# A hybrid decoder block: the b/a projection in two passes over one stationary tile, and the output projection with stationary activations

## The chip, the core and the metric

The kernel runs on one core of a Trainium2 chip. The metric is the device time of one execution in microseconds (us); several executions are timed and the median counts. TensorE appears in the profile as PE (matmuls) and PEld (loads of the stationary operand), VectorE as DVE, ScalarE as ACT, GpSimd as POOL, SyncE as SP.

## What is computed

One layer over 16 learned meta tokens and 512 positions of width 2048, all in float32:

```python
xn = rmsnorm(h, norm_w)
proj = xn @ w_in              # u, z_pool, q, k, v, z_dn, b (16), a (16), gate_pool, gate_dn
beta = sigmoid(b); g = -exp(A_log) * softplus(a + dt_bias)
y_pool = pooling mixer(u) * silu(z_pool)
y_dn = gated delta rule(q, k, v, beta, g), rmsnorm, * silu(z_dn)
merged = sigmoid(gate_pool) * (y_pool @ w_pool_out) + sigmoid(gate_dn) * (y_dn @ w_dn_out)
h = h + merged @ w_o
return rmsnorm(h[:, 16:], final_norm_w)
```

The two places of the change are the 32 columns b and a of `proj`, and the last two lines: `merged @ w_o` (512 x 2048 by 2048 x 2048), the residual and the final norm.

## The kernel before

Every large product is made of three matmuls. Each float32 operand is split into a high part in a reduced format (F32R; ACT copies it) and a low part (DVE subtracts the high part from the value), and high x high, high x low and low x high are accumulated in PSUM. The contraction has 16 tiles of 128 (`KT`, the k tiles), and `product` at L515 records all of these matmuls, so they are told apart by their tiles.

The stages in order: x is normed, transposed and split; then windows of the input projection, with the pooling branch and the delta rule interleaved between the matmuls (moving operand `xh`, `xl`, stationary `wh`, `wl`); then stage B, the two branch projections and the merge (moving `yh`, `yl`); then stage C, the output projection (moving `mh`, `ml`). Each engine has its own program, written by hand; semaphores order them. ACT and DVE split weights two windows ahead of PE, SP loads raw weights of 1 MB ahead of that.

**b/a.** In the first window pair `table_steps` multiplies x by the 32 columns: high and low parts lie in two zeroed tiles `wbh` and `wbl`, 16 k tiles x 3 terms x 2 halves of 264 tokens (`HALF`), into banks `pg[0]` and `pg[1]`. DVE copies rows 0 to 47 to `ba`, and five transposes turn them to token-major (L580, L581).

**Stage C.** `window_c` keeps a 128 x 128 piece of `w_o` stationary and moves 512 tokens; 48 matmuls give one tile of 128 output columns by 512 tokens in one bank of `pj`. ACT copies it to `ot`, and `back` transposes it in four pieces to `pg[0]`, so that DVE can add x (`residual`), ACT can sum squares and DVE can multiply by the norm weight (`weigh`). There are 16 such column tiles. PE's program puts each `back` between two windows of 24 matmuls, one or two windows after the tile it turns; the last `back` stands after all matmuls. When the last column tile is there, DVE sums the squares of all four token tiles, ACT takes the root, DVE and ACT scale `res`, and SP issues eight stores of 512 KB. PE waits in `window_c` for `loc` (the low splits) and `c_evac`, and in `back` for `c_evac` and `c_ssq`.

Of the kernel before, what the change touches and what calls it, by code (L numbers as in the profile page):

```python
# [71 lines left out]
NGATE = 2 * D // CW  # L72
NCP = CP_GATE0 + NGATE

# [7 lines left out]
CZERO = CONES + P  # L82
# [12 lines left out]
def constants():  # L95

    import numpy as np

    c = np.zeros((P, NCOLS), np.float32)
    c[:, CI:CI + P] = np.eye(P)  # L100
    s = np.arange(P)
    c[:, CUP:CUP + C] = np.where(s[:, None] <= s[None], 0.0, NEG)
    c[:, CU:CU + P] = s[:, None] <= s[None]
    c[:, CONES:CONES + P] = 1.0
    c[:, CODD] = s // BS % 2
    c[:, CEPS] = EPS
    return c
# [9 lines left out]
def build(nc, x, meta_tokens, norm_w, w_in, conv_w, A_log, dt_bias, pool_mix, pool_scale, dn_norm_w,  # L117
# [8 lines left out]
    with outer:  # L126
# [47 lines left out]
        def layout(number):  # L174
# [54 lines left out]
        sums = lay.tensor("sums", [2, P])  # L229
# [20 lines left out]
        wbh = lay.tensor("wbh", [KT, P], F32R)  # L250
        wbl = lay.tensor("wbl", [KT, P], F32R)
# [10 lines left out]
        ot = lay.tensor("ot", [SEQ])  # L262
# [12 lines left out]
        xres = lay.tensor("xres", [4, D])  # L275
# [6 lines left out]
        bwh, bwl, cwh, cwl = wh, wl, wh, wl  # L282
        rawc = [rawb[:, 0], rawb[:, 1], rawb[:, 2], rawc3[:, :, :]]
        spare = table[:, :, :, :].rearrange("p a k n -> p (a k n)")
        ssp = spare[:, 0:4 * KT].rearrange("p (n k) -> p n k", n=4)
        fin = spare[:, 4 * KT:4 * KT + 12].rearrange("p (a n) -> p a n", a=3)
# [4 lines left out]
        banks = [pj[0][:, 0, :], pj[0][:, 1, :], pj[1][:, 0, :], pj[1][:, 1, :]]  # L291

# [46 lines left out]
        hic, loc, pec, c_evac, c_tr, res_done = sem("hic"), sem("loc"), sem("pec"), sem("c_evac"), sem("c_tr"), sem("res_done")  # L339
        xres_loaded, xrest_loaded, fnw_loaded, c_ssq = sem("xres_loaded"), sem("xrest_loaded"), sem("fnw_loaded"), sem("c_ssq")  # L340
        weighed, fin_last = sem("weighed"), sem("fin_last")
        fin_sum, fin_sqrt, fin_rstd, fin_done, out_stored = (
            sem("fin_sum"), sem("fin_sqrt"), sem("fin_rstd"), sem("fin_done"), sem("out_stored"))
# [68 lines left out]
        def _(sp):  # L412
# [16 lines left out]
            sp.dma_start(sums[:, :, :], consts[:, CU:CU + 2 * P].rearrange("p (i c) -> p i c", i=2)).then_inc(ba_loaded, 16)  # L429
# [47 lines left out]
            def load_c(cp, par, first):  # L477
                for h in range(2):
                    slot = 2 * par + h
                    if first:  # L480
                        if slot < 3:

                            sp.wait_ge(lob, 24 * (D // CW) + 4 * slot - 8)
                        else:
                            sp.wait_ge(peb, 6 * (D // CW))
                    else:
                        need(sp, loc, 16 * cp + 4 * h - 20)
                    sp.dma_start(rawc[slot],
                                 w_o[0, h * UK * P:(h + 1) * UK * P, bass.ds(cp * CW, CW)].rearrange("(k p) c -> p k c", p=P)
                                 ).then_inc(rawc_loaded[slot], 16)  # L490

            load_c(0, 0, True)
            load_c(1, 1, True)
            x_rows = x[0].rearrange("(n p) d -> p n d", p=P)
            sp.dma_start(xres[:, :, 0:CW], x_rows[:, :, 0:CW]).then_inc(xres_loaded, 16)
            sp.dma_start(xres[:, :, CW:D], x_rows[:, :, CW:D]).then_inc(xrest_loaded, 16)
            sp.dma_start(fnw[:, :], final_norm_w.unsqueeze(0).broadcast_to([P, D])).then_inc(fnw_loaded, 16)
            with sp.Fori(1, D // CW // 2) as i:
                load_c(2 * i, 0, False)
                load_c(2 * i + 1, 1, False)  # L500
            for n in (0, 3, 1, 2):
                for hf in range(2):
                    if n == 3:
                        sp.wait_ge(fin_last, hf + 1)
                    else:
                        sp.wait_ge(fin_done, 2 * n + hf + 1)
                    sp.dma_start(out[0, n * P:(n + 1) * P, hf * 1024:(hf + 1) * 1024],
                                 res[:, n, hf * 1024:(hf + 1) * 1024]).then_inc(out_stored, 16)
# [4 lines left out]
        def _(pe):  # L513
# [52 lines left out]
            def table_steps(cp, j, q):  # L566

                if (cp, j, q) == (0, 1, 3):

                    pe.wait_ge(ba_lo, 2)  # L570
                    for kt in range(KT):
                        for w, xx, first, last in ((wbh, xh, True, False), (wbh, xl, False, False), (wbl, xh, False, True)):
                            for i in range(2):
                                mm = product(pg[i][:, 0:HALF], w[:, kt, :], xx[:, kt, i * HALF:(i + 1) * HALF],
                                             first and kt == 0, last and kt == KT - 1)
                    mm.then_inc(ba_mm, 1)
                if (cp, j, q) == (0, 3, 0):
                    pe.wait_ge(ba_row, 4)
                    for n in range(NCH):
# [236 lines left out]
            def back(count):  # L816

                pe.wait_ge(c_evac, count)
                need(pe, c_ssq, 4 * (count - 1))
                for n in range(4):  # L820
# [967 lines left out]
```

## Time and profile before

| | us |
|---|---|
| median of 3 runs | 2000.94 (2000.26 to 2001.14) |
| profiled execution | 2000.11 |
| its span | 1998.5 |
| PE busy in it | 1958.5 |
| PEld, DVE, ACT, POOL busy | 1736.5, 927.0, 738.6, 80.1 |

The span is the time from the first to the last event of one execution. Busy times of PE overlap, since a matmul starts before the one in front has ended; the pace of PE is read from the distance between two starts. The chain of waits goes back from the last instruction and names at each step what released it. The clock column of the stretches is the granted share of 2.4 GHz: 1.00 is 2.4 GHz, 0.50 is 1.2 GHz.

### The profile page before, as it was taken

To read this page: it belongs to the slowest core of one execution; us is meant where nothing else is said; L and a number is where in the kernel's file an instruction comes from. 1 tells how busy PE (TensorE), PEld (TensorE's weight loads), DVE (VectorE), ACT (ScalarE), POOL (GpSimd) and SP (SyncE) were. 2 spreads that over 40 slices of the span, in tenths; PEclk is the share of its full clock that TensorE was granted. 3 is DMA by queue.
4 is the path that set the end of the run, shared out by engine and by line. 5 is a ranking of instruction groups with operands and counts; after the bars stand their busy time and mean duration, and the time that the engine had idled before them with its cause. 6 is when DMAs were issued, how large, how long until landed. Compare 5 with 4: busy or idle time off the path is not lost.

```text
span 1998.5 us, 36313 instructions
## 1 busy us (share of the span) xinstructions
PE 1958.5 (98%) x13820; PEld 1736.5 (87%) x13820; DVE 927.0 (46%) x2373; ACT 738.6 (37%) x2211; POOL 80.1 (4%) x106
## 2 busy tenths in 40 slices
PE   6999999999999999999999999999999999999996
PEld 5888899999999999999999988788888888888885
DVE  6233443655556565555656544322225444343332
ACT  5322223435353443535344353323235222233332
POOL 4000000000000000000000000000000000000000
PEclk8999999999999999999999999999999999999998
DMA  6133342333233343323324332343363534335322
GB/s 220 54 101 100 100 134 91 109 106 90 75 118 88 97 110 106 89 76 118 88 89 118 101 106 88 124 143 112 105 225 116 158 115 137 117 125 212 105 63 84
DMA packets 229493, 225.64 MB, mean 113 GB/s; under 512 B 33665, under 2 KB 214874, under 8 KB 228714
## 3 DMA queue, kind: packets, MB, share of 16 engines
q1 hardware_dynamic: 167090, 180.10, 27.7%
q10 hardware_dynamic: 55944, 22.63, 4.5%
q0 software_dynamic: 6336, 21.08, 3.4%
q8 instruction: 100, 1.64, 0.4%
q14 instruction: 23, 0.19, 0.0%
HBM read 199.58 MB, written 25.30 MB: 113 GB/s over the span
## 4 chain that ended last, share of the span: by engine, by line
PE 96%; ACT 1%; DVE 1%; issue 0%; POOL 0%; DMA 0%; ACTq 0%; DVEq 0%; SPq 0%
PE pj L515 86%; PE pg L515 7%; PE pt L515 2%; PE pt L662 1%; PE pg L764 0%; POOL xl L1711 0%; PE pg L821 0%; ACT xsquare L895 0%; DVE fst L1238 0%; DVE res L1691 0%; DMA xt<-in_meta_tokens 0%; DVE xl L1244 0%; ACT wh L862 0%; ACT xh L862 0%; ACT L1195 0%
## 5 line engine op out<-in xcount | busy, mean ns | idle before, releaser
L515 PE MATMUL pj<-xh,wh 128*128 128x264 f32 (+2 forms) x2688 | 737.0, 328 | 3.2 <-DVE wl L1213 3.2
L515 PE MATMUL pj<-xl,wh 128*128 128x264 f32 (+2 forms) x2688 | 717.5, 321 | 0.0
L515 PE MATMUL pj<-xh,wl 128*128 128x264 f32 (+2 forms) x2688 | 716.1, 321 | 0.0
L1213 DVE TENSOR_TENSOR wl<-raw,wh 128x256 fp32r<-128x256 f32 x896 | 344.9, 423 | 611.4 <-ACT wh L862 609.3
L515 PEld LDWEIGHTS pj<-xh,wh 128*128 128x128 f32 x2688 | 446.3, 189 | 48.0 <-DVE wl L1213 3.6
L515 PEld LDWEIGHTS pj<-xh,wl 128*128 128x128 f32 x2688 | 446.6, 189 | 38.2
L515 PEld LDWEIGHTS pj<-xl,wh 128*128 128x128 f32 x2688 | 446.1, 188 | 37.8 <-issue 1.0
L862 ACT ACTIVATE wh<-raw 128x256 fp32r<-128x256 f32 x896 | 306.4, 407 | 63.6 <-issue 43.9
L862 ACT ACTIVATE wh<-rawb 128x256 fp32r<-128x256 f32 x288 | 97.8, 406 | 182.2 <-PE pj L515 181.2
L515 PE MATMUL pj<-yh,wh 128*128 128x512 f32 x384 | 149.4, 389 | 0.0
L515 PE MATMUL pj<-yl,wh 128*128 128x512 f32 x384 | 149.4, 389 | 0.0
L515 PE MATMUL pj<-yh,wl 128*128 128x512 f32 x384 | 149.4, 389 | 0.0
L1562 DVE TENSOR_TENSOR wl<-rawb,wh 128x256 fp32r<-128x256 f32 x192 | 69.6, 420 | 92.2 <-ACT wh L862 92.2
L1379 DVE SCALAR_TENSOR_TENSOR stg<-xin,convcur,stg 128x528 f32<-128x528 f32 x144 | 109.9, 763 | 0.2
L515 PE MATMUL pj<-mh,wh 128*128 128x512 f32 x256 | 101.0, 394 | 0.0
L515 PE MATMUL pj<-mh,wl 128*128 128x512 f32 x256 | 99.8, 390 | 0.0
L515 PE MATMUL pj<-ml,wh 128*128 128x512 f32 x256 | 99.7, 390 | 0.0
L1058 ACT ACTIVATE stg<-pj 128x512 f32<-128x512 f32 x32 | 19.2, 598 | 192.3 <-PE pj L515 192.3
L862 ACT ACTIVATE xin<-pj 128x528 f32<-128x528 f32 (+1 forms) x48 | 29.2, 608 | 165.0 <-PE pj L515 135.9
L515 PEld LDWEIGHTS pj<-yl,wh 128*128 128x128 f32 x384 | 72.1, 188 | 15.1
L515 PEld LDWEIGHTS pj<-yh,wl 128*128 128x128 f32 x384 | 72.1, 188 | 14.9
L515 PEld LDWEIGHTS pj<-yh,wh 128*128 128x128 f32 x384 | 72.1, 188 | 14.9
(209 smaller groups left out, 1581.3 us busy)
## 6 DMA issues: line engine op xcount, KB each, us to landing
raw<-in_w_in SPq DMA_DIRECT2D x112, 1024.0 KB, 5.7
rawb<-in_w_dn_out SPq DMA_DIRECT2D x16, 1024.0 KB, 6.3
rawb<-in_w_o SPq DMA_DIRECT2D x12, 1024.0 KB, 5.5
gates_scratch<-stg ACTq DMA_DIRECT2D x32, 256.0 KB, 2.1
rawb<-in_w_pool_out SPq DMA_DIRECT2D x8, 1024.0 KB, 5.5
gst<-gates_scratch POOLq DMA_DIRECT2D x32, 256.0 KB, 3.0
yraw<-branch_scratch SPq DMA_DIRECT2D x1, 5632.0 KB, 22.2
xt<-in_x SPq DMA_DIRECT2D x4, 1024.0 KB, 6.4
```

What stands on the lines that cost most here:

```text
L515: return pe.matmul(dst, lhs, rhs, start=start, stop=stop)
L662: mm = pe.transpose(pt[rows, i * P:(i + 1) * P], src, ident)
L862: return act.activation(dst, src, ACT.Copy)
L1058: act.activation(gates_sb[c], pj[c][:, 0, :], ACT.Sigmoid).then_inc(proj_evac, 1)
L1213: tt(wl[:, j, 2 * q:2 * q + 2, :], raw[:, 2 * par + h, 2 * q:2 * q + 2, c * P:(c + 1) * P], wh[:, j, 2 * q:2 * q + 2, :].bitcast(F32), ALU ...
L1379: dve.scalar_tensor_tensor(acc, xin[:, src_tap:src_tap + T], w, acc, ALU.mult, ALU.add).then_inc(conv_step, 1)
L1562: tt(bwl[:, u, 2 * q:2 * q + 2, :], rawb[:, u, 2 * q:2 * q + 2, c * P:(c + 1) * P], bwh[:, u, 2 * q:2 * q + 2, :].bitcast(F32), ALU.subtra ...
```

## The change

**b/a.** High and low parts share one tile `wb`: columns 0 to 47 high, 64 to 111 low. Each k tile now takes two terms, `xh` and `xl`, against that tile, so the two halves of the output's rows are the products with the high and with the low part. DVE copies rows 0 to 111, and five products with a selection matrix (a third block of `sums`, loaded with 64 KB more) add the two parts and turn them to token-major in one.

**Stage C.** The activations become stationary and the weights move. The output is cut into 4 blocks of 512 columns (`CB`); in a block each k tile serves 4 token tiles by 3 terms, into 4 banks, and the blocks use the banks of `pg`/`pt` and of `pj` in turn. The result has tokens on the partitions, so `ot`, the evacuation and `back` are gone; `residual` adds a bank to x, which is loaded into `res` itself. The split weights are 16 slices of 512 columns, 8 in `wh`/`wl`, 8 in the new `cwh1`/`cwl1`, each refilled when PE has done with it (`pec`). The last block runs one token tile after the other, with sums of squares, root, scaling and two stores for each. PE's loop over column pairs becomes straight code of 768 matmuls. Lines taken out that the listing above shows are left out below.

```diff
+CB = 512
+NCB = D // CB
...
+    c[0:48, CSEL:CSEL + 48] = np.eye(48)
+    c[64:112, CSEL:CSEL + 48] = np.eye(48)
...
-        wbh = lay.tensor("wbh", [KT, P], F32R)
-        wbl = lay.tensor("wbl", [KT, P], F32R)
+        wb = lay.tensor("wb", [KT, P], F32R)
...
-        xres = lay.tensor("xres", [4, D])
+        cwh1 = lay.tensor("cwh1", [UK, CB], F32R)
+        cwl1 = lay.tensor("cwl1", [UK, CB], F32R)
...
+        bwh, bwl = wh, wl
+        rawc = [raw_slot.rearrange("p k c -> p (k c)").rearrange("p (k c) -> p k c", c=CB)
+                for raw_slot in (rawb[:, 0], rawb[:, 1], rawb[:, 2], rawc3[:, :, :])]
+        def cw_slices(first, second):
+            low = first[:, :, :, :].rearrange("p a k c -> p (a k c)")
+            return [low[:, k * CB:(k + 1) * CB] for k in range(UK)] + [second[:, k, :] for k in range(UK)]
+        cwh, cwl = cw_slices(wh, cwh1), cw_slices(wl, cwl1)
...
+        cbanks = [[bank[:, :] for bank in (pg[0], pg[1], pg[2], pt)], banks]
...
-            sp.dma_start(sums[:, :, :], consts[:, CU:CU + 2 * P].rearrange("p (i c) -> p i c", i=2)).then_inc(ba_loaded, 16)
+            sp.dma_start(sums[:, :, :], consts[:, CU:CU + 3 * P].rearrange("p (i c) -> p i c", i=3)).then_inc(ba_loaded, 16)
...
+            def load_c(u):
+                if u < 3:
+                    sp.wait_ge(lob, 24 * (D // CW) + 4 * u - 8)
+                elif u == 3:
+                    sp.wait_ge(peb, 6 * (D // CW))
+                else:
+                    sp.wait_ge(loc, 4 * (u - 4) + 4)
+                blk, part = u // 4, u % 4
+                sp.dma_start(rawc[u % 4],
+                             w_o[0, part * 4 * P:(part + 1) * 4 * P, blk * CB:(blk + 1) * CB].rearrange("(k p) c -> p k c", p=P)
+                             ).then_inc(rawc_loaded[u % 4], 16)
+            for u in range(6):
+                load_c(u)
...
+            for i in range(2):
+                sp.dma_start(res[:, :, i * 1024:(i + 1) * 1024], x_rows[:, :, i * 1024:(i + 1) * 1024]).then_inc(res_loaded, 16)
...
+            for u in range(6, 4 * NCB):
+                load_c(u)
+            for n in range(4):
+                sp.wait_ge(scaled_low, n + 1)
+                sp.dma_start(out[0, n * P:(n + 1) * P, 0:1024], res[:, n, 0:1024]).then_inc(out_stored, 16)
+                sp.wait_ge(scaled_high, 2 * n + 2)
+                sp.dma_start(out[0, n * P:(n + 1) * P, 1024:D], res[:, n, 1024:D]).then_inc(out_stored, 16)
...
-                        for w, xx, first, last in ((wbh, xh, True, False), (wbh, xl, False, False), (wbl, xh, False, True)):
+                        for xx, first in ((xh, True), (xl, False)):
                             for i in range(2):
-                                mm = product(pg[i][:, 0:HALF], w[:, kt, :], xx[:, kt, i * HALF:(i + 1) * HALF],
-                                             first and kt == 0, last and kt == KT - 1)
+                                mm = product(pg[i][:, 0:HALF], wb[:, kt, :], xx[:, kt, i * HALF:(i + 1) * HALF],
+                                             first and kt == 0, not first and kt == KT - 1)
...
+                    sel = sums[0:112, 2, 0:48]
                     for n in range(NCH):
-                        mm = pe.transpose(pg[2][:, 48 * n:48 * (n + 1)], ba[0:48, tokens(n)], cst[0:48, CI:CI + 48])
-                    mm = pe.transpose(pg[2][0:META, 48 * NCH:48 * (NCH + 1)], ba[0:48, 0:META], cst[0:48, CI:CI + 48])
+                        mm = product(pg[2][:, 48 * n:48 * (n + 1)], ba[0:112, tokens(n)], sel, True, True)
+                    mm = product(pg[2][0:META, 48 * NCH:48 * (NCH + 1)], ba[0:112, 0:META], sel, True, True)
...
+            def tile_terms(blk, kt, n):
+                own = slice(n * P, (n + 1) * P)
+                for m, w, one, last in ((mhs, cwh, True, False), (mhs, cwl, False, False), (mls, cwh, False, True)):
+                    mm = product(cbanks[blk % 2][n], m[kt][:, own], w[kt], one and kt == 0, last and kt == KT - 1)
+                return mm
+            for blk in range(NCB - 1):
+                if blk == 1:
+                    pe.wait_ge(mg_done, KT)
+                if blk > 1:
+                    pe.wait_ge(res_done, 4 * (blk - 1))
+                for kt in range(KT):
+                    if blk == 0:
                         pe.wait_ge(m_lo, kt + 1)
...
+                    pe.wait_ge(loc, KT * blk + kt + 1)
+                    for n in range(4):
+                        mm = tile_terms(blk, kt, n)
+                    mm.then_inc(pec, 1)
+            for n in range(4):
+                pe.wait_ge(res_done, 4 * (NCB - 3) + n + 1)
+                for kt in range(KT):
+                    if n == 0:
+                        pe.wait_ge(loc, KT * (NCB - 1) + kt + 1)
+                    mm = tile_terms(NCB - 1, kt, n)
+                mm.then_inc(c_done, 1)
...
+            def split_c(blk, kt):
+                if kt % 4 == 0:
+                    act.wait_ge(rawc_loaded[kt // 4], 16 * blk + 16)
+                if blk > 0:
+                    act.wait_ge(pec, KT * (blk - 1) + kt + 1)
+                elif kt < 6:
+                    act.wait_ge(peb, 6 * (D // CW) - 2 + kt // 2)
+                elif kt < UK:
+                    act.wait_ge(mg_done, KT)
+                else:
+                    act.wait_ge(peb, 6 * (D // CW))
+                copy(cwh[kt], rawc[kt // 4][:, kt % 4, :]).then_inc(hic, 1)
...
+            def squares(blk, n):
+                act.wait_ge(res_done, 4 * blk + n + 1)
+                act.activation(cbanks[blk % 2][n], res[:, n, blk * CB:(blk + 1) * CB], ACT.Square,
+                               accum_out=ssp[:, n, blk:blk + 1]).then_inc(c_ssq, 1)
+            for kt in range(4, KT):
+                split_c(0, kt)
+            for blk in range(1, NCB):
+                for kt in range(KT):
+                    split_c(blk, kt)
+                if blk == NCB - 1:
+                    act.activation(spare[:, 80:81], eps, ACT.Sqrt)
                 for n in range(4):
...
+                    squares(blk - 1, n)
+            for n in range(4):
+                squares(NCB - 1, n)
+                act.wait_ge(fin_sum, n + 1)
+                act.activation(fin[:, 1, n:n + 1], fin[:, 0, n:n + 1], ACT.Sqrt, bias=eps, scale=1.0 / D).then_inc(fin_sqrt, 1)
+                act.wait_ge(fin_rstd, n + 1)
+                act.wait_ge(weighed, 4 * (NCB - 1))
+                act.activation(res[:, n, 0:1024], res[:, n, 0:1024], ACT.Copy, scale=fin[:, 2, n:n + 1]).then_inc(scaled_low, 1)
...
-                        dve.tensor_copy(ba[0:48, i * HALF:(i + 1) * HALF], pg[i][0:48, 0:HALF]).then_inc(ba_row, 1)
+                        dve.tensor_copy(ba[0:112, i * HALF:(i + 1) * HALF], pg[i][0:112, 0:HALF]).then_inc(ba_row, 1)
...
+            def residual(blk, n):
+                if blk < NCB - 1:
+                    dve.wait_ge(pec, KT * (blk + 1))
+                else:
+                    dve.wait_ge(c_done, n + 1)
+                dve.wait_ge(res_loaded, 32)
+                part = res[:, n, blk * CB:(blk + 1) * CB]
+                tt(part, part, cbanks[blk % 2][n], ALU.add).then_inc(res_done, 1)
+            def weigh(blk, n):
+                dve.wait_ge(c_ssq, 4 * blk + n + 1)
+                dve.wait_ge(fnw_loaded, 16)
+                cols = slice(blk * CB, (blk + 1) * CB)
+                tt(res[:, n, cols], res[:, n, cols], fnw[:, cols], ALU.mult).then_inc(weighed, 1)
+            for kt in range(4, KT):
+                split_c(0, kt)
+            for blk in range(1, NCB):
+                for kt in range(KT):
+                    split_c(blk, kt)
+                for n in range(4):
+                    residual(blk - 1, n)
+                for n in range(4):
+                    weigh(blk - 1, n)
+            last = slice((NCB - 1) * CB, D)
+            for n in range(4):
+                residual(NCB - 1, n)
+                dve.wait_ge(c_ssq, 4 * (NCB - 1) + n + 1)
+                dve.tensor_reduce(fin[:, 0, n:n + 1], ssp[:, n, :], AX_X, ALU.add).then_inc(fin_sum, 1)
+                dve.wait_ge(fin_sqrt, n + 1)
+                dve.reciprocal(fin[:, 2, n:n + 1], fin[:, 1, n:n + 1]).then_inc(fin_rstd, 1)
+                dve.wait_ge(fin_rstd, n + 1)
+                dve.wait_ge(weighed, 4 * (NCB - 1))
+                dve.scalar_tensor_tensor(res[:, n, last], res[:, n, last], fin[:, 2, n:n + 1], fnw[:, last],
+                                         ALU.mult, ALU.mult).then_inc(scaled_high, 1)
+                dve.tensor_scalar(res[:, n, 1024:last.start], res[:, n, 1024:last.start], fin[:, 2, n:n + 1], None,
+                                  ALU.mult).then_inc(scaled_high, 1)
...
-            pool.memset(wbh[:, :, :].bitcast(F32), 0.0).then_inc(ba_zero, 1)
-            pool.memset(wbl[:, :, :].bitcast(F32), 0.0).then_inc(ba_zero, 1)
+            pool.memset(wb[:, :, :].bitcast(F32), 0.0).then_inc(ba_zero, 1)
```

In TensorE's program, at the first `back` of the loop in stage C (`pj0`, `pg0` are PSUM banks, `ot` the evacuated tile), before:

```order
L515 MATMUL pj0<-mh0,wh 128x512
L515 MATMUL pj0<-ml,wh 128x512
L515 MATMUL pj0<-mh0,wl 128x512
L821 MATMUL pg0<-cst,ot 128x128 [waits c_ssq,c_evac]
L821 MATMUL pg0<-cst,ot 128x128 x3
L515 MATMUL pj0<-mh1,wh 128x512 [waits loc]
L515 MATMUL pj0<-ml,wh 128x512
L515 MATMUL pj0<-mh1,wl 128x512
```

And the first k tile of stage C in the change, behind the branch that closes stage B's loop:

```order
L815 COMPARE_AND_BRANCH
L521 MATMUL pg0<-wh,mh0 128x512 [waits loc,m_lo]
L521 MATMUL pg0<-wl,mh0 128x512
L521 MATMUL pg0<-wh,ml 128x512
L521 MATMUL pg1<-wh,mh0 128x512
L521 MATMUL pg1<-wl,mh0 128x512
L521 MATMUL pg1<-wh,ml 128x512
L521 MATMUL pg2<-wh,mh0 128x512
L521 MATMUL pg2<-wl,mh0 128x512
L521 MATMUL pg2<-wh,ml 128x512
L521 MATMUL pt<-wh,mh0 128x512
L521 MATMUL pt<-wl,mh0 128x512
```

The transposes are gone from between the matmuls; the operands have changed sides, and the bank changes after every third matmul.

The end of VectorE's program before (`table` holds the sums and factors of the final norm):

```order
L1657 TENSOR_TENSOR res<-pg0,xres 128x4x128 [waits c_tr]
L1648 TENSOR_TENSOR res<-res,fnw 128x4x128 [waits c_ssq]
L1684 TENSOR_REDUCE table<-table 128x4
L1686 RECIPROCAL table<-table 128x4 [waits fin_sqrt]
L1691 TENSOR_SCALAR res<-res,table 128x1024 [waits fin_rstd]
L1691 TENSOR_SCALAR res<-res,table 128x1024 x5
```

And of the change, the last of the four token tiles (`c_done` counts tiles that PE has finished):

```order
L1629 TENSOR_TENSOR res<-res,pj1 128x512 [waits res_loaded,c_done]
L1651 TENSOR_REDUCE table<-table 128x1 [waits c_ssq]
L1653 RECIPROCAL table<-table 128x1 [waits fin_sqrt]
L1656 SCALAR_TENSOR_TENSOR res<-res,table,fnw 128x512 [waits weighed,fin_rstd]
L1658 TENSOR_SCALAR res<-res,table 128x512
```

What stood once for all 512 tokens now stands four times, each time behind the matmuls of one token tile.

## Rows read from the trace of the kernel before

**Rows 1.** The page: its span, and busy time of each engine (share, instructions)

```profile
span 1998.5 us, 36313 instructions
...
PE 1958.5 (98%) x13820; PEld 1736.5 (87%) x13820; DVE 927.0 (46%) x2373; ACT 738.6 (37%) x2211; POOL 80.1 (4%) x106
```

**Rows 2.** The list of waits of PE: us in total, times, longest

```profile
PE pj L515 <- DVE wl L1213: 3.2, 1, 3.2
```

**Rows 3.** The chain that ended last, stage C: start us, us, what

```profile
1952.65 10.92 PE pj L515 x48
1964.00 10.92 PE pj L515 x48
```

**Rows 4.** The timeline in stage C: start us, us, engine, line, operation, tiles

```profile
1799.47 0.39 PE L515 MATMUL pj<-mh,wh 128*128 128x512 f32 x1
...
1802.38 0.69 DVE L1601 TENSOR_TENSOR ml<-merged,mh 128x512 fp32r<-128x512 f32 x1 [0.70 <-ACT mh L862]
...
1807.63 0.39 PE L515 MATMUL pj<-mh,wh 128*128 128x512 f32 x1
...
1815.57 0.39 PE L515 MATMUL pj<-mh,wl 128*128 128x512 f32 x1
```

**Rows 5.** The timeline of the end, from PE's last large matmul to the stores

```profile
1980.44 0.39 PE L515 MATMUL pj<-mh,wl 128*128 128x512 f32 x1
1980.87 0.60 ACT L862 ACTIVATE ot<-pj 128x512 f32<-128x512 f32 x1 [3.46 <-PE pj L515]
...
1982.21 0.69 DVE L1657 TENSOR_TENSOR res<-pg,xres 128x512 f32<-128x512 f32 x1 [4.08 <-PE pg L821]
...
1982.94 0.28 ACT L1171 ACTIVATE pt<-res 128x128 f32<-128x128 f32 x1
...
1984.03 0.19 ACT L1171 ACTIVATION_READ_ACCUMULATOR pt<-res 128x1 f32 x1
...
1984.85 0.21 DVE L1684 TENSOR_REDUCE table<-table 128x4 f32<-128x64 f32 x1
...
1985.64 2.19 ACT L1203 ACTIVATE res<-res,table 128x1024 f32<-128x1024 f32 x2 [0.24 <-DVE table L1686]
...
1986.42 7.91 SPq L507 DMA_DIRECT2D out<-res  x8
```

**Rows 6.** The tile res: duration ns min/median/max, first and last start

```profile
L507 SPq DMA_DIRECT2D out<-res x8: 362/1193/1217, 1986.4 to 1993.1; - x8
L1691 DVE TENSOR_SCALAR res<-res,table x6: 747/751/753, 1985.6 to 1989.0; 128x1024 f32<-128x1024 f32 x6
...
DMA to landing us min/median/max: 2.7/4.9/5.0
```

**Rows 7.** The chain that ended last, around b/a and in a delta step

```profile
48.63 11.69 PE pg L515 x96
...
67.64 0.38 PE pg L580 x4
...
938.42 1.78 PE pg L515 x16
```

**Rows 8.** Three stretches: us, then each engine's busy us, PEclk, DMA share, GB/s

```profile
36.20:38.40 2.20, 2.20 (x12) 2.20 (x11) 2.20 (x4) 2.20 (x9) 2.20 (x3) 0.50 0.00 0
40.00:60.00 20.00, 20.00 (x166) 20.00 (x166) 4.65 (x16) 3.06 (x9) 1.97 (x2) 1.00 0.37 119
1800.00:1820.00 20.00, 20.00 (x92) 16.55 (x91) 8.37 (x21) 7.42 (x26) 0.00 (x0) 1.00 0.98 367
```

**Rows 9.** The timeline of PE in the gate windows, two matmuls of 512 columns

```profile
1499.66 0.40 PE L515 MATMUL pj<-xl,wh 128*128 128x512 f32 x1
...
1502.90 0.40 PE L515 MATMUL pj<-xh,wh 128*128 128x512 f32 x1
```

**Rows 10.** The timeline of PE near the start, pairs of 264 columns

```profile
37.10 0.64 PE L515 MATMUL pj<-xh,wl 128*128 128x264 f32 x2
37.54 0.64 PE L515 MATMUL pj<-xh,wh 128*128 128x264 f32 x2
```

More of the change, by code:

```diff
@@ L475, in _ @@
                 load_b(jp, False)
[L477 to L490, printed above, removed]
@@ L814, in _ @@
             mls = [ml[:, k, :] for k in range(KT)]
[L816 to L820, printed above, removed]
-                    mm = pe.transpose(pg[0][:, n * P:(n + 1) * P], ot[:, n * P:(n + 1) * P], ident)
-                mm.then_inc(c_tr, 1)
-            def window_c(cp, c, h, first):
-                pe.wait_ge(loc, 16 * cp + 8 * c + 4 * h + 4)
-                if h == 0:
-                    if first:
-                        pe.wait_ge(mg_done, KT - 1 + c)
-                    else:
-                        need(pe, c_evac, 2 * cp + c - 1)
-                for k in range(UK):
-                    kt = h * UK + k
-                    if first and c == 0:
-                        pe.wait_ge(m_lo, kt + 1)
-                    for w, yy, one, last in ((cwh, mhs, True, False), (cwh, mls, False, False), (cwl, mhs, False, True)):
-                        mm = product(pj[c][:, 0, :], w[:, 2 * c + h, k, :], yy[kt], one and kt == 0, last and kt == KT - 1)
-                mm.then_inc(pec, 1)
@@ L839, in pair_c @@
-            def pair_c(cp, first):
-                for j in range(4):
-                    window_c(cp, j // 2, j % 2, first)
-                    if j == 0 and not first:
-                        back(2 * cp)
-                    if j == 2:
-                        back(2 * cp + 1)
-            pair_c(0, True)
-            pair_c(1, False)
-            with pe.Fori(1, D // CW // 2) as i:
-                pair_c(2 * i, False)
-                pair_c(2 * i + 1, False)
-            back(2 * (D // CW))
+            def tile_terms(blk, kt, n):
[3 more added lines that the diff above has]
+                return mm
@@ L1660, in pair_c @@
-            def pair_c(cp, par, first, last=False):
-                for j in range(4):
-                    for q in range(4):
-                        if not (last and j >= 2):
-                            split_c(*target(cp, par, j), q)
-                        if q == 3 and j == 0 and not first:
-                            residual(2 * cp)
-                        if q == 3 and j == 2:
-                            residual(2 * cp + 1)
-                        if q == 3 and j == 1 and not first:
-                            weigh(2 * cp)
-                        if q == 3 and j == 3:
-                            weigh(2 * cp + 1)
```

142 lines of the change are left out of this document (23 added, 119 removed).

## The prediction

> **What bounds the kernel now.** I read the page's first block, then the waits of TensorE, then the chain that ended last, and then the timeline of the two places the change touches. The page shows PE busy for 1958.5 us of a span of 1998.5 [rows 1]. That number is not enough, since matmuls overlap, so I looked at what PE waits for: one wait of 3.2 us on a weight split is listed, the first one of the kernel, and none later [rows 2]. So once the first window runs PE sets the pace, and an instruction taken from PE shortens the span by its own time, unless the work that feeds PE is then late. In the output projection (stage C) the chain is PE alone: 48 matmuls in 10.92 us, then the next 48 start 11.35 us after the first [rows 3]. The missing 0.43 us are the four transposes `back` at L821. At the end PE is no longer the bound: the last matmul starts at 1980.44 and the span ends at 1998.5, so 18.06 us are a serial tail [rows 1, 5].
>
> **The stream of stage C.** Both kernels run 768 matmuls of 512 columns there. Before, the first starts at 1799.47 and the last at 1980.44 [rows 4, 5], which is 180.97 us. Inside an undisturbed piece 36 matmuls lie between 1807.63 and 1815.57 [rows 4], 35 steps of 0.2269 us; 767 such steps are 174.0 us. So the 15 groups of transposes inside the stream (the sixteenth lies in the tail) cost 7.0 us. The change has none: what PE computes has tokens on the partitions, as `res` wants it. Take **−7.0** (lower bound 15 x 0.43 = 6.5). What may replace them:
>
> - The feed. PE now waits per k tile for a split of 512 columns. In block 0 the tiles 0 to 3 are split while the last window of stage B runs, as two quarter windows were before, and they hold 48 matmuls, 10.9 us. Tile 4 comes behind the last high and low part of `merged`; the low part started 2.9 us after the first matmul of C [rows 4], and one ACT copy (0.60 [rows 5]) and one DVE operation of 512 columns (0.69 [rows 5]) follow. So it is ready about 5 us after the start, with 6 us to spare, and from then on ACT and DVE need 0.6 and 0.7 us per tile where PE takes 12 x 0.227 = 2.7. In later blocks a slice is refilled as soon as PE has left it, 15 tiles or 41 us ahead of its next use. At a block's turn four residuals and four squares stand between the splits, about 4 x 0.69 + 4 x 0.79 = 6 us on two engines: again inside the 41 us. The last block runs through all 16 tiles in one token tile, 0.68 us each, but its splits were made during block 2 except the last, which has 10 us. Cost nothing; without the cover it would be 6 us per turn.
> - The loads. x goes into `res` (4 MB), the norm row and four weight loads are queued on SP around the start of C. The window 1800 to 1820 moved 367 GB/s with PE busy for 20.00 of 20.00 us [rows 8], and the residuals need x only 43 us after the start. On SP the loads of x stand behind a weight load that waits for the low split of tile 7, some 8 us after the start; that leaves 35 us for about 8 MB, 22 us at that rate. Cost nothing.
> - The three accumulations per bank, then the next bank. No row has 512 columns with such a rotation. The nearest are the b/a matmuls, 264 columns, alternating between two banks at every matmul: 11.69 us for 96, 0.1218 each [rows 7]. The extra over the bare columns is of the same size there (264 columns at 2.4 GHz are 0.110) as in stage C without rotation (0.2133 of 0.2269). So I take 0, up to +3 us (256 changes of bank by 0.012).
>
> **The b/a projection.** 96 matmuls become 64; PE is the chain there: 32 x 0.1218 = **−3.9**. The window 40 to 60 has PE busy for all of its 20.00 us [rows 8], and no wait on a split follows, so what comes behind slides forward. Its five transposes (four of them 0.38 us [rows 7]) become five full-precision products with a selection matrix. A full-precision product leaves two matmul records in this trace: the eight products of 128 columns in a step of the delta rule stand as 16, in 1.78 us [rows 7], 0.11 each. Ten of these bound the five at 1.1 us; the lower bound is that they cost what the transposes cost. I take **+0.5** (0 to +0.7), nearer to the products. One of POOL's two zero fills falls away; DVE waited for both before it split b/a, but PE takes b/a up only after two windows: nothing.
>
> **The tail.** Before: evacuation to `ot`, four transposes, residual, squares, `weigh`, sums for all four token tiles, and only then eight scalings and eight stores. The first store is issued at 1986.42 [rows 5]; stores land 2.7 us after issue when alone and 5.0 in a row, the last is issued at 1993.1 [rows 6] and so lands near 1998.1. That is 1.28 us for each 512 KB, and the stores set the end. After: three token tiles are finished 33, 22 and 11 us ahead, and one is left. Its steps, from the start of the last matmul: result readable +0.43 (1980.44 to 1980.87), residual 0.69, hand-over 0.04, square of 512 columns 0.60 (as the copy of 512) plus accumulator read 0.19, hand-over 0.04, from the sum to the start of the scaling 0.79 (1984.85 to 1985.64), ACT scaling 1024 columns 1.14 (half of 2.19 plus start-up; DVE's two pieces, 0.69 and some 0.4, are as long), store issue 0.03, landing 2.7, the second store 1.28, end 0.4 [rows 5, 6]. The sum is 8.3 us against 18.06: **−9.7**. Bounds: −7.5 if each of the two stores takes the 5.0 us of a queue, −11.0 if the second lands with the first.
>
> **Sum.** −7.0 − 3.9 + 0.5 − 9.7 = −20.1. The profiled execution took 2000.11 us, 1.6 more than its span, so 1980.0 for it; the median of the runs shown is 0.83 higher, 2000.94, and I put the forecast beside that: **1980.8 us**.
>
> **Rivals.**
> *The pace of the x stages (A).* Matmuls of the same size with x as the moving operand step at 0.2314: 14 steps from 1499.66 to 1502.90 [rows 9]. The trace doesn't show why; there x lies in rows of 528 columns, here weights lie in rows of 512 like the m tiles, which step at 0.2269. If the weights as moving operand went at the slower pace, 768 x 0.0045 = 3.5 us come back: 1984.3; half of it if only the slices in `cwh1` and `cwl1`, which are newly placed, do.
> *The early gain is given back (B).* If the windows behind b/a then wait for splits or loads, 3.4 us return: 1984.2. Against it: no such wait exists in the list now [rows 2].
> *Slower (C).* PE's clock falls while it changes banks. At the start of the kernel the granted clock was 0.50, 1.2 GHz, right after PE had waited, and a pair of 264 columns then stepped 0.44 us [rows 8, 10] against 2 x 0.1218 at a granted clock of 1.00. Stage C's matmul would take 0.2269 x 0.44 / 0.2436 = 0.410, 0.183 more. The change is slower than before from 20.1 / 0.183 = 110 such matmuls on, one in seven; if half of stage C ran so, 1980.8 + 384 x 0.183 = 2051. Against it: b/a and the windows beside it alternate banks at every matmul at a granted clock of 1.00 [rows 8], and the new stream has fewer pauses than the old one. The Trainium skill, "TensorE: Matmul & The Clock Gate", section "A second HAM failure mode: psum-queue depth-cycling", reports a kernel that cycled through PSUM banks, had small idle gaps between its groups and moved between the two clock levels; by that rule C would decide. The trace agrees with neither its gaps nor its clock in the 40 to 60 window.
> *The tail is as long as before (D).* If the stores of three tiles were not out early: 1990.5. The steps wait per token tile, so I see no cause.
>
> **How the numbers follow.** Forecast 0.82, A 0.08, B 0.04, C 0.03, D 0.02, and 0.01 for an end within 0.2% of before. 0.2% (4 us) is about what a measurement of this kernel can tell from no change. The forecast's own bounds: best 7.0 + 3.9 + 11.0 − 0 = 21.9, so 1979.0, and 1978.2 if the runs come out as far below as the profiled one did; worst 6.5 + 3.9 − 0.7 − 3 + 7.5 = 14.2, so 1986.7. The range takes in A and B and nearly all of that: **1978 to 1986.5**. Faster: forecast, A, B, D, 0.96; same 0.01; slower 0.03.
>
> **What would show it.** Chain of waits: stage C one PE piece, matmul steps of 0.227, about 174 us from first to last start, no L821. b/a piece 7.8 us, 64 matmuls. Timeline: after PE's last matmul one residual, one square, one scaling, two stores, about 8.3 us. Wrong if waits of PE on `wl`, `cwl` or `res` appear in stage C, if its granted clock is below 1.00, if the step is 0.231, or if the list of waits gains one on DVE behind b/a.

## The result, and the profile after

The changed kernel takes **1974.97 us** (1974.61 to 1976.0) against 2000.6 in the same comparison: ratio 0.9873, 95% interval 0.9856 to 0.989. Faster was right, but the forecast was 1980.8, and the time lies 3 us below the low end of the range. The profiled execution took 1974.61 us; its span is 1972.7, which is 25.8 less than before [rows 1].

The page of the changed kernel, and the whole list of what PE waits for (us in total, times, longest):

```profile
span 1972.7 us, 35647 instructions
...
PE 1943.8 (99%) x13729; PEld 1725.5 (87%) x13729; DVE 921.4 (47%) x2313; ACT 721.3 (37%) x2040; POOL 78.4 (4%) x105
```

```profile
PE pt L553 <- DMA prow<-in_dn_norm_w: 8.4, 1, 8.4
PE pj L565 <- DVE fst L1218: 6.5, 3, 3.3
PE pj L521 <- DVE wl L1193: 3.2, 1, 3.2
PE pj L565 <- DVE xt L1231: 2.1, 1, 2.1
PE pg L772 <- DVE oo L1506: 0.5, 1, 0.5
PE pt L670 <- ACT vtok L982: 0.4, 1, 0.4
```

Nothing in it belongs to stage C: no wait on `cwl`, `ml` or `res`. The granted clock there is 1.00 (columns as in rows 8):

```profile
1795.00:1960.00 165.00, 165.00 (x729) 136.62 (x729) 59.90 (x98) 50.24 (x96) 0.00 (x0) 1.00 0.34 126
```

The four terms of the sum are read from the rows that follow. The chain that ended last (start us, us, what) has the b/a piece and two of stage C's blocks:

```profile
48.83 7.81 PE pg L521 x64
...
1834.41 43.52 PE pj L521 x192
...
1921.45 43.53 PE pj L521 x192
```

The timeline of PE at the selection products, then at the start of stage C:

```profile
63.80 1.18 PE L521 MATMUL pg<-sums,ba 112*128 112x48 f32 x10
64.91 0.51 PE L521 MATMUL pj<-xh,wh 128*128 128x264 f32 x2
```

```profile
1790.73 0.39 PE L521 MATMUL pg<-wh,mh 128*128 128x512 f32 x1
1790.96 0.39 PE L521 MATMUL pg<-wl,mh 128*128 128x512 f32 x1
1791.19 0.39 PE L521 MATMUL pg<-wh,ml 128*128 128x512 f32 x1
1791.41 0.39 PE L521 MATMUL pg<-wh,mh 128*128 128x512 f32 x1
```

And the end, from the last matmul to the last store's issue (all engines):

```profile
1964.59 0.39 PE L521 MATMUL pj<-cwh,ml 128*128 128x512 f32 x1
1965.01 0.69 DVE L1629 TENSOR_TENSOR res<-res,pj 128x512 f32<-128x512 f32 x1 [7.54 <-PE pj L521]
1965.73 0.60 ACT L1165 ACTIVATE pj<-res 128x512 f32<-128x512 f32 x1 [8.25 <-DVE res L1629]
...
1967.20 1.15 ACT L1183 ACTIVATE res<-res,table 128x1024 f32<-128x1024 f32 x1 [0.23 <-DVE table L1653]
...
1968.38 0.33 SPq L512 DMA_DIRECT2D out<-res  x1
1968.76 0.43 SPq L514 DMA_DIRECT2D out<-res  x1
```

| stretch | before | after | measured | in the sum |
|---|---|---|---|---|
| start to the first b/a matmul | 48.63 | 48.83 | +0.2 | 0 |
| b/a matmuls [rows 7] | 11.69 | 7.81 | -3.9 | -3.9 |
| stage C, first to last matmul [rows 4, 5] | 180.97 | 173.86 | -7.1 | -7.0 |
| tail [rows 1, 5] | 18.06 | 8.1 | -9.9 | -9.7 |
| from the end of b/a to stage C | 1739.15 | 1734.09 | **-5.1** | +0.5 |
| span | 1998.5 | 1972.7 | -25.8 | -20.1 |

The fifth row holds the miss (its times: 60.32 to 1799.47 before, 56.64 to 1790.73 after). The selection products are in it: from their start to the next large matmul 64.91 - 63.80 = 1.11 us, against 0.43 for the transposes, +0.7. So 5.7 us were gained in a stretch where the change touches nothing else.

**Where they went.** Laid side by side matmul by matmul, the two traces keep their distance through nearly all large matmuls, and the changed kernel gains 0.2 to 0.9 us once in each of the seven passes of the delta-rule loop, 4.6 us together, always at a burst of tiny products `pg<-tm,mk` (16 full-precision ones, two records each). Another 0.9 comes at a burst `pg<-st,dec` behind the loop, and the rest in small steps. The timeline of PE in one pass, before:

```profile
744.07 0.69 PE L515 MATMUL pg<-tm,mk 32*32 32x32 f32 x31
745.04 0.18 PE L515 MATMUL pg<-tm,mk 32*32 32x32 f32 x1 [0.28 <-issue]
745.26 0.59 PE L515 MATMUL pt<-kvm,st 16*16 16x128 f32 x4
745.78 0.51 PE L515 MATMUL pj<-xh,wh 128*128 128x264 f32 x2
```

and after:

```profile
739.34 0.62 PE L521 MATMUL pg<-tm,mk 32*32 32x32 f32 x27
739.77 0.27 PE L521 MATMUL pt<-kvm,st 16*16 16x128 f32 x1
739.78 0.26 PE L521 MATMUL pg<-tm,mk 32*32 32x32 f32 x5
739.88 0.48 PE L521 MATMUL pt<-kvm,st 16*16 16x128 f32 x3
740.30 0.52 PE L521 MATMUL pj<-xh,wh 128*128 128x264 f32 x2
```

From the burst's start to the next large matmul: 745.78 - 744.07 = 1.71 us before, 740.30 - 739.34 = 0.96 after. Over the seven passes it is 1.17 to 1.88 before and 0.96 to 1.01 after. Before, PE stops ahead of the burst's last record, and the releaser is "issue": it waits for nothing that another engine does. The list of waits of the kernel before had it all along:

```profile
PE pg L515 <- issue: 2.4, 6, 0.7
```

Five of the six lie at this burst and one at `pg<-st,dec`. The row understates the loss: it lists 2.4 us where the two traces differ by 5.5, and the passes at 510.97 and 627.42 lose 0.2 and 0.5 us without a listed wait.

The view of the DMA queues for 741 to 746 of the kernel before (40 slices of 0.125 us) shows what moved just then:

```profile
DMA  0000000006000000000000000000000000000000
...
q8 instruction: 1, 0.02, 1.6%
```

One packet of 16 KB of instructions starts at 742.2, and PE goes on at 745.04, 2.8 us later; at three other passes (resuming at 861.96, 978.96, 1095.79) and at `pg<-st,dec` (1209.58) the distance is 2.7 to 2.8 us, and at the first pass (395.09) 2.2. **Theory P**: PE's program is fetched in blocks, and where a block ends with many tiny matmuls PE is through it before the next one is there. The change takes 53 instructions out of PE's program ahead of the loop (a matmul record comes with a load, so it is two instructions, and a full-precision product four: 32 reduced-format matmuls fewer are 64, five transposes turned into products are 10 more, a wait 1 more), so the same burst lies elsewhere in its block. **Rival S**: the gain (5.4 us in the expectations below, which take the profiled execution, 1974.61, against the 1980.0 forecast for it) is work or waits that one of the two parts of the change saves by what it does. The Trainium skill, "Advanced Engine Details and Errata", section "ISA Cache", gives a line of 16 KB, 256 instructions. The packet's size agrees; the 256 is borne out by the runs below, in which 53 instructions fewer and 204 more, 257 apart, do the same.

### The profile page after: what moved, and what is told of

Same layout as the page of the kernel before. It is cut to its first block, busy times and chain, and to the rows that moved or that the text cites. A ratio compares the mean times of both kernels' runs of the same rounds, so it can differ in the third digit from the quotient of the medians.

```text
span 1972.7 us, 35647 instructions
## 1 busy us (share of the span) xinstructions
PE 1943.8 (99%) x13729; PEld 1725.5 (87%) x13729; DVE 921.4 (47%) x2313; ACT 721.3 (37%) x2040; POOL 78.4 (4%) x105
## 4 chain that ended last, share of the span: by engine, by line
PE 97%; ACT 1%; DVE 1%; issue 0%; POOL 0%; DMA 0%; ACTq 0%; SPq 0%; DVEq 0%
PE pj L521 82%; PE pg L521 10%; PE pt L521 3%; PE pt L670 1%; PE pg L772 0%; POOL xl L1679 0%; DVE fst L1218 0%; ACT xsquare L892 0%; DMA xt<-in_meta_tokens 0%; PE pj L565 0%; DVE xl L1224 0%; ACT wh L859 0%; DVE xt L1231 0%; ACT L1025 0%; ACT L1055 0%
## 5 line engine op out<-in xcount | busy, mean ns | idle before, releaser
L859 ACT ACTIVATE wh<-rawb 128x256 fp32r<-128x256 f32 (+1 forms) x224 | 85.1, 437 | 216.8 <-PE pj L521 194.2
L1010 ACT ACTIVATE oo<-pt,cur 128x128 f32<-128x128 f32 x64 | 20.1, 364 | 155.8 <-PE pt L521 155.8
L1565 DVE TENSOR_TENSOR gst<-gst,pj 128x512 f32<-128x512 f32 x32 | 20.6, 684 | 55.5 <-PE pj L521 55.5
L1718 POOL DMA_DIRECT2D branch_scratch<-zst x8 | 6.0, 745 | 910.2 <-DVE zst L1511 910.2
```

Of the source, the lines that this page charges most:

```text
L859: return act.activation(dst, src, ACT.Copy)
L1010: act.activation(oo[:, at, :], pt[:, h * HD:(h + 1) * HD], ACT.Copy, scale=cur[:, EG, at:at + 1]).then_inc(o_inter, 1)
L1565: tt(gst[c][:, i, :], gst[c][:, i, :], pj[c][:, i, :], ALU.mult).then_inc(mg_step, 1)
L1718: pool.dma_start(y_d[bass.ds(PW + CW * d, CW), :].rearrange("(h e) t -> e h t", e=P), zst[:, :, :]).then_inc(y_stored, 16)
```

## The experiments

### The two parts apart

The kernel before with the b/a part alone (stage C as it was), and with the stage C part alone (b/a as it was). In the first:

```diff
-                        for w, xx, first, last in ((wbh, xh, True, False), (wbh, xl, False, False), (wbl, xh, False, True)):
+                        for xx, first in ((xh, True), (xl, False)):
...
-                        mm = pe.transpose(pg[2][:, 48 * n:48 * (n + 1)], ba[0:48, tokens(n)], cst[0:48, CI:CI + 48])
+                        mm = product(pg[2][:, 48 * n:48 * (n + 1)], ba[0:112, tokens(n)], sel, True, True)
```

The second has all other lines of the change.

> Only the b/a change in the kernel before; stage C and the tail as they were. Theory P (the extra 5.4 us come from the place of TensorE's code: 53 instructions fewer ahead of the loop over the delta rule move the end of a block of fetched code out of a burst of small matmuls, so that PE no longer runs dry there once per pass): the shift is the same as in the change, so -3.3 us for b/a itself and -5.4 in the delta rule, 2000.6 - 8.7 = 1991.9. Theory S (the extra 5.4 us belong to stage C's new code or to the removal of its work on ACT, DVE and SP): -3.3 alone, 1997.3, and PE still lists waits put down to issue in the delta rule.

> Only stage C and the tail are changed; b/a as before, so TensorE's code ahead of the delta loop stands where it stood. Theory P: -7.1 (transposes) and -9.9 (tail), nothing in the delta rule: 2000.6 - 17.0 = 1983.6, with six waits put down to issue as before. Theory S: the 5.4 us are gained here too, 1978.2.

Measured, with 2001.5 us for the kernel before: b/a alone **1992.33** (ratio 0.9955, 0.9939 to 0.9972), stage C alone **1984.31** (0.9917, 0.9901 to 0.9934). So the unforecast gain comes with b/a, whose own work saves 3.2 (3.9 less 0.7) and whose kernel gains 9. In the list of waits of the kernel with stage C alone the old row is still there, and it is gone from the other:

```profile
PE pg L519 <- issue: 2.0, 6, 0.4
```

### Moving the code without changing the work

First with extra products between the windows, in `table_steps` ahead of the b/a transposes: 51 of them in the kernel before (204 instructions, which is 52 short of a block, so the burst's end falls where the change has it), and 13 in the changed kernel (52 instructions, which puts it back).

```diff
+                    for _ in range(51):
+                        product(pg[2][0:32, 0:16], sums[0:32, 0, 0:32], sums[0:32, 1, 0:16], True, True)
```

> The kernel before with 51 small products (32 rows, 16 columns, overwritten later) added once in the first windows: 204 more TensorE instructions, which puts the code of the loop at the same place within a block of 256 instructions as in the change. Theory P: some 1.5 us for the products and -5.4 in the delta rule, so work is added and the time falls: about 1996.7. Theory S or any theory in which code place does not matter: 2002.1.

> The changed kernel with 13 such products, 52 more TensorE instructions: the loop's code stands within one instruction of where it stood before the change. Theory P: the stalls of the kernel before come back, +5.4 and some 0.4 for the products: 1975.0 + 5.8 = 1980.8. Theory S: 1975.4.

Measured: **2001.66** (1.0003, 0.9993 to 1.0012) and **1982.76** (0.9913, 0.9896 to 0.993). The second has the stalls back, as P says, though it took 2 us more than P's 1980.8: matmul by matmul against the changed kernel it is 1.2 us late behind the added products, where 0.4 was expected, and 6.5 more at the start of stage C.

```profile
PE pt L521 <- issue: 3.6, 7, 0.6
...
PE pg L521 <- issue: 0.4, 1, 0.4
```

The first is a miss in the total. Its loop did lose the stall (matmul by matmul it catches up 5.2 us on the kernel before between the padding and stage C), but the padding cost 5: the timeline shows 3.4 us for the products themselves, and then pairs of 264 columns stepping 0.44 us, with a granted clock that averages 0.62 in 71.5 to 76 (columns as in rows 8).

```profile
67.71 3.40 PE L515 MATMUL pg<-sums 32*32 32x16 f32 x102
...
73.43 0.65 PE L515 MATMUL pj<-xh,wh 128*128 128x264 f32 x2
73.87 0.65 PE L515 MATMUL pj<-xl,wh 128*128 128x264 f32 x2
```

```profile
71.50:76.00 4.50, 4.50 (x25) 4.50 (x25) 1.98 (x11) 3.34 (x5) 0.00 (x0) 0.62 0.01 4
```

Then with increments of a semaphore that nothing waits for, laid into PE's three last waits before the first window, where PE is idle:

```diff
+                for _ in range((0, 0, 0, 68, 68)[i]):
+                    pe.sem_inc(pe_idle, 1)
                 pe.wait_ge(x_scaled, i + 1)
...
+            for _ in range(68):
+                pe.sem_inc(pe_idle, 1)
```

(18, 17 and 17 in the changed kernel.)

> The kernel before, with 204 semaphore increments on TensorE that nothing waits for, 68 in each of its three last waits before the first window (2.3 to 3.3 us of idle time each). They add no matmul and lie in idle time; they only move all the code behind them by 204 instructions, which puts the end of the burst of 32x32 products at the place that it has in the changed kernel (52 instructions earlier or 204 later is the same place within a block of 256). Theory P (the 5.4 us that the forecast lacked come from where the burst lies within the blocks in which TensorE's instructions are fetched): no wait on issue at the burst, 0.8 us less in each of seven passes of the delta loop, 2001.5 - 5.4 = 1996.1 us (1995 to 1998). Rival S (those 5.4 us are work or waits that the shorter b/a projection saves): 2001.5 us, and the burst as long as before.

> The changed kernel with 52 such semaphore increments in the same three waits, which puts the burst back at the place that it has in the kernel before. P: the waits on issue come back, 0.8 us in each of seven passes, 1975.0 + 5.4 = 1980.4 us (1979.5 to 1982). S: 1975.0 us.

Measured, with 2000.86 for the kernel before: **2010.14** (1.0046, 1.0029 to 1.0063) and **1980.7** (0.9896, 0.988 to 0.9913). The second hits P's 1980.4 with no work added in the loop, and its burst is stretched as in the kernel before, with the stop one record later, right behind the burst:

```profile
742.56 0.69 PE L522 MATMUL pg<-tm,mk 32*32 32x32 f32 x32
743.65 0.59 PE L522 MATMUL pt<-kvm,st 16*16 16x128 f32 x4 [0.39 <-issue]
744.17 0.52 PE L522 MATMUL pj<-xh,wh 128*128 128x264 f32 x2
```

The first missed because 68 increments take up to 9.7 us (0.14 each), far more than the idle time; the first window starts 14.9 us late. Its loop is short all the same.

```profile
PE pj L562 <- issue: 16.9, 2, 9.7
...
PE pj L516 <- issue: 6.9, 1, 6.9
```

So the last run of this kind takes the 51 products again, but 17 in each of the three waits:

```diff
+                for _ in range((0, 0, 0, 17, 17)[i]):
+                    product(pg[2][0:32, 0:16], cst[0:32, CI:CI + 32], cst[0:32, CI:CI + 16], True, True)
                 pe.wait_ge(x_scaled, i + 1)
```

> The kernel before, with 51 products of 32x32 by 32x16 from constants (204 instructions) on TensorE, 17 in each of its three last waits before the first window. The two earlier runs that moved the code of the kernel before by 204 instructions had padding that cost more than it moved: products in the middle of the projection cost 3.5 us and 1.5 more at a lower clock behind them, semaphore increments cost 14.9 us. Here a product takes 0.07 us at a granted clock of 1.00 and so about 0.14 at 0.50, 17 of them 2.3 us, and the three waits are 2.3, 3.0 and 3.3 us long, so the padding should cost under 1 us. P: no wait on issue at the burst, 4.5 to 5.4 us less in the delta loop, 1996 to 1997.5 us. S: 2001 to 2002 us, the loop as long as before.

Measured: **1994.99** against 2000.83 (0.9972, 0.9961 to 0.9983), 1 us below P's range. Fifty-one useless products make the kernel before 5.8 us faster. The timeline shows them inside the waits, which shrink, and the first window only 0.27 us later than before (35.41 against 35.14):

```profile
32.29 1.25 PE L515 MATMUL pg<-cst 32*32 32x16 f32 x34
35.41 0.55 PE L515 MATMUL pj<-xh,wh 128*128 128x264 f32 x2 [1.88 <-DVE wl L1218]
...
742.81 0.62 PE L515 MATMUL pg<-tm,mk 32*32 32x32 f32 x27
...
743.77 0.51 PE L515 MATMUL pj<-xh,wh 128*128 128x264 f32 x2
```

The burst takes 0.96 us, as in the changed kernel. All runs side by side; the pass is the mean distance between the starts of the same piece of the chain (30 matmuls, 5.63 us) over the six steps from pass to pass, the burst is the time from its start to the next large matmul in the seven passes, and the place is the end of the burst, counted in instructions along PE's program, modulo 256 (only its differences matter):

| kernel | place | pass, us | burst, us | listed issue wait |
|---|---|---|---|---|
| before | 197 | 116.78 | 1.17 to 1.88 | yes |
| stage C alone | 197 | 116.82 | 1.16 to 1.85 | yes |
| changed, 13 products | 196 | 116.97 | 1.61 to 1.84 | yes |
| changed, 52 increments | 196 | 116.88 | 1.44 to 1.84 | yes |
| changed | 144 | 116.11 | 0.96 to 1.01 | no |
| b/a alone | 144 | 116.12 | 0.96 to 1.00 | no |
| before, 51 products late | 146 | 116.18 | 0.96 | no |
| before, 204 increments | 145 | 116.15 | 0.96 | no |
| before, 51 products early | 145 | 116.16 | 0.96 to 1.01 | no |

That the place decides is shown, in both kernels and in both directions, for the two neighbourhoods tried, 144 to 146 and 196 to 197. The stop itself fits a block that ends at place 196: it comes one record before the end of a burst that ends at 197, and right behind one that ends at 196. That the late packet is what PE waits for is read from the distance between the two, not tested by itself: all 28 listed waits on issue in the four kernels that stall end 2.2 to 3.1 us after the start of such a packet.

### The tail

The changed kernel with its last block in the order of the first three, so that four token tiles end together:

```diff
-            for n in range(4):
-                pe.wait_ge(res_done, 4 * (NCB - 3) + n + 1)
-                for kt in range(KT):
+            pe.wait_ge(res_done, 4 * (NCB - 2))
+            for kt in range(KT):
+                pe.wait_ge(loc, KT * (NCB - 1) + kt + 1)
+                for n in range(4):
```

> The changed kernel with the last block of the output projection in the order of the first three: all four token tiles of a k tile, then the next k tile, so that four token tiles end together. If finishing token tiles one by one is what shortened the tail (T1): the stores of 4 MB all come behind the last matmul: 0.43 + 0.69 + 0.79 + 0.79 + 1.14 us to the first store, then seven more at 1.28, landing 2.7, end 0.4, so 15.9 us against 8.1, 1975.0 + 7.8 = 1982.8 us (1982 to 1985). If the transposes and the evacuation that fell away are what shortened it (T2): the tail stays within 1 us of 8.1, 1975 to 1976 us.

Measured: **1982.92** (0.9912, 0.9895 to 0.9928), as T1 says; the tail is 1981.2 - 1964.78 = 16.4 us. Its inner order is not that of T1's working, though. The rows show a token tile's steps every 3.25 us, one tile after the other, and the last store issued 11.9 us after the last matmul; the stores only follow:

```profile
1964.78 0.39 PE L521 MATMUL pj<-cwh,ml 128*128 128x512 f32 x1
...
1971.87 1.15 ACT L1183 ACTIVATE res<-res,table 128x1024 f32<-128x1024 f32 x1 [0.23 <-DVE table L1653]
...
1975.12 1.15 ACT L1183 ACTIVATE res<-res,table 128x1024 f32<-128x1024 f32 x1 [0.23 <-DVE table L1653]
...
1976.67 0.43 SPq L514 DMA_DIRECT2D out<-res  x1
```

So of the 9.9 us, finishing token tiles while PE still works brings 8.3. The other 1.6 remain without it: the dropped transposes and evacuation are in them, together with the different order of the finishing steps, which no run separates.

### Why x steps slower than m

Rival A's open point: 512-column matmuls step at 0.2314 with x and at 0.2269 with m. Five runs tried the operands' places in SBUF: rows of x further apart (544 columns), the same with the rest of the working area left at its offsets, everything 32 and 96 bytes later, and the weights laid out so that a k tile starts at the same offset modulo 256 bytes as its x. The edits, in this order (`XP` is 544, `xl` and `wl` are treated alike, the working area starts 304 and in the second run 320 columns earlier to make room; the pad has 8 and 24 columns; in `whp` k tile k lies in group k % 4, 16 columns behind its start):

```diff
-        xh = lay.tensor("xh", [KT, T], F32R)
+        xh = lay.tensor("xh", [KT, XP], F32R)[:, :, XP - T:XP]
...
+        pad = sb("pad", [P, 8])
...
-        wh = lay.tensor("wh", [4, UK, P], F32R)
+        whp = lay.tensor("wh", [4, 4, 2 * P + 16], F32R)
```

> The changed kernel with the rows of xh and xl 544 columns apart in SBUF instead of 528 (16 unused ones ahead of each), so that the moving operand of half of the k tiles starts at the offset within 256 bytes at which the m tiles start. It looks into rival A's open point, why 512-column matmuls step at 0.2314 with x and at 0.2269 with m. If that hangs on the start address (A1): half of the matmuls of the x windows step at 0.2269, 2688 x 0.0045 / 2 = 6 us less, 1969 us. If it doesn't (A2): 1975.0 us (1974 to 1976).

> The changed kernel with rows of xh and xl 544 columns apart as in the run with 1983.2 us, but with everything else at the offset within 256 bytes that it has in the changed kernel (there, all tensors of the working area had moved by 64 bytes more as a side effect, and matmuls of the branch and output stages, which have no x, stepped at about 0.230 in place of 0.2269). A1 (the step hangs on the offsets of the operands): those stages are back at 0.2269, and the x windows, half of whose rows now start at offset 160 like m and half at 32, step at 0.227 to 0.231 on average: 1963 to 1974 us. A2 (it hangs on the pitch of the rows, 544 being worse than 528): all stages slow as in that run, 1983 us.

> The changed kernel with one unused tensor of 32 bytes per partition ahead of the working area, so that every tensor of it starts 32 bytes later (offset 192 within 256 bytes in place of 160); no pitch is changed. A1: the steps of the branch and output stages change, as they did at 224 (0.230); by how much at 192 is open, 0.226 to 0.235: 1973 to 1985 us and not 1975. A2: 1975.0 us (1974 to 1976).

> The same with 96 bytes, so that every tensor of the working area starts at a multiple of 256 bytes. A1: the steps of the branch and output stages change again, to a value of 0.2133 (512 columns at 2.4 GHz) to 0.235: 1945 to 1990 us and not 1975. A2: 1975.0 us (1974 to 1976).

> The changed kernel with the split weights of the x windows stored so that a k tile's stationary tile starts at the same offset within 256 bytes as the k tile of x that moves against it (x rows are 2112 bytes apart, so their starts go round four offsets 64 bytes apart; the weights' tiles, 512 bytes apart, all had one). Nothing else moves against other things. The runs before this one leave this reading: the step hangs on the difference between the two operands' starts, 0.2267 at 0, 0.233 at 64 bytes, and slower on average for the mixtures; moving both together changed nothing. A3 (so it is): the 2688 matmuls of 512 columns with x go from 0.2315 to 0.2267, 12 to 13 us less, 1962 to 1963 us. A4 (the partner is the next stationary tile, which loads meanwhile): one matmul in three, the last of a k tile, keeps 0.233, 1966 to 1967 us. A2 (the pace has another cause): 1974 to 1976 us.

Measured: **1983.23, 1976.61, 1975.29, 1974.86 and 1976.26** us. The first two lie in the range of neither of their two readings; the third and fourth are A2's, and the last is 0.3 us above A2's. None is faster than the changed kernel beyond its spread, and A1, A3 and A4 all fall as they were put: x still steps at 0.232 on average in the second and in the last. The first shows that places can matter. There stage C steps 0.227 with the slices in `wh` and 0.233 with those in `cwh1`, the one group of stage C that kept its address while the stationary tiles moved by 1216 bytes (twelve matmuls take 2.72 us, then 2.80):

```profile
1815.49 0.39 PE L522 MATMUL pg<-wh,mh 128*128 128x512 f32 x1
...
1818.21 0.39 PE L522 MATMUL pg<-cwh,mh 128*128 128x512 f32 x1
...
1821.01 0.39 PE L522 MATMUL pg<-cwh,mh 128*128 128x512 f32 x1
```

What relation of places it is stays open; moving everything together changes nothing, and making the starts equal modulo 256 bytes doesn't help x.

## Why the prediction was wrong

- **Stage C, -7.0: right.** -7.1, steps of 0.227, no wait on the feed, nothing for the change of bank. Rival A fell for this kernel (the weights as moving operand, the new slices too, keep m's pace), and so did C: the granted clock in 1795 to 1960 is 1.00.
- **b/a, -3.9 and +0.5: right** in size (-3.88, and +0.7, the upper of its two bounds). Rival B fell: nothing behind it waits.
- **The tail, -9.7: right**, -9.9, and for the stated reason, as the order of the last block shows. D fell.
- **The step that failed** is in the first part: "an instruction taken from PE shortens the span by its own time, unless the work that feeds PE is then late". It was built on the list of waits, of which only the waits on splits were weighed [rows 2]. The same list has "issue: 2.4, 6, 0.7", six times that PE waits for no other engine, and the prediction says nothing of it. The runs showed in its place that these stops cost 5.5 us and come and go with the place of the code, with no work that feeds PE late. With it the sum would have had one more term, 0 to about -5.7, since any edit ahead of the loop moves the code, and a range that takes in 1975. That it turned out a gain is luck: in the other direction the omission would have cost as much, since a change of this size can also bring the stall in, as 52 instructions do in the changed kernel (+5.7).
- The range's low end was built from the bounds of the terms that were seen. All of those came out within 0.3 us; it failed by a term that was missing.

## What to carry to other kernels

Read every row of the bounding engine's list of waits, "issue" too, and look up where it sits: the stall here hung on the place of the code and not on the work, so any edit ahead of it could remove it or bring it in. When a part of a change gains more than its work, compare the traces matmul by matmul before giving the part the credit; a few idle instructions in a wait are then a cheap test, and a cheap gain. Where the tail is serial, let the last work end piece by piece.

## What the runs showed of the hardware

- At the waits on issue of the four kernels that stall in or behind the delta loop PE went on 2.2 to 3.1 us after an instruction packet of 16 KB had started, and the kernel before lost 0.2 to 0.9 us per pass at a burst of tiny products.
- A burst of 102 records of 32x16 products in 3.4 us was followed by a granted clock that averaged 0.62 up to 76 us, pairs stepping 0.44 us as at 1.2 GHz in rows 8, though PE had not waited. The delta loop's own bursts, some 110 such records in 1.2 us, are not followed by that (granted clock 1.00 in 731 to 741 of the changed kernel).
- Semaphore increments on PE took up to 0.14 us each (68 in 9.7 us, in which a fetch may lie too).
- The step of 512-column matmuls was 0.233 where the stationary operand had moved by 1216 bytes and the moving one had kept its place, against 0.227 before the move; moving all tensors together by 32 or 96 bytes left it at 0.227.
